# One layer of a pooling and RG-LRU backbone on eight cores: modulation weights taken as moving data, mix steps taken earlier, FFN up weights cast to bf16 in memory ahead of their use

### What is the reference?

```python
m = silu(cond) @ w_mod + b_mod                 # (1024) @ (1024 x 6144), for c and for c_ctx
sh1, sc1, ga1, sh2, sc2, ga2 = split(m, 6)
h  = rmsnorm(x, g_pre_mix) * (1 + sc1) + sh1   # also of ctx
u_pool, u_lru, u_gate, g_pool, g_lru = split(h @ w_in)
y_pool = grouped_matmul(window_means(u_pool) - u_pool) * pool_scale   # windows 2, 4, 8, 16
y_lru  = (scan_forward + scan_backward) * gelu(u_gate)
mix = (sigmoid(g_pool) * (y_pool @ w_proj_pool) + sigmoid(g_lru) * (y_lru @ w_proj_lru)) @ w_out
x  = x + ga1 * rmsnorm(mix, g_post_mix)
g, u = split((rmsnorm(x, g_pre_ffn) * (1 + sc2) + sh2) @ w_up)
f  = (gelu(depthwise_conv3x3(g)) * u) @ w_down
x  = x + ga2 * rmsnorm(f, g_post_ffn)
```

### Which lines change?

The weights of the first 40 modulation pieces are laid out anew: a piece is now two stretches of 512 outputs by 128 inputs, and the weights are the moving operand, while the two conditioning columns are stationary. Four pieces make a row of 512 outputs (two partitions, one for each condition). ScalarE copies the row to SBUF and four small f32 matmuls with the identity turn it into columns. The last 8 pieces keep the old form. The loads of the first 16 pieces are single, in eight slots, and all but the first eight stand behind the first group of x.

In the merge, `mix(i)` and `tr(i)` come earlier; the multiplication by the gain row now reads PSUM first (`gain1`, `gain2`) and no longer waits for the reciprocal root; the scale by it moves into the addition (`resid1`, `resid2`). ScalarE does three and VectorE five of the eight shift-and-scale tiles of each group (before four and four). The two gain vectors are transposed on TensorE before they are stored. In recurrent blocks 0 to 5, GpSimd issues four transfers each that cast `wup` from f32 to a bf16 tensor `wupS`, memory to memory; the FFN loads read it.

```diff
+    wupS = nc.dram_tensor("wupS", [24, 128, 2048], BF16, kind="Internal").ap()
-        wmb = [cp.f(2048) for _ in range(4)]
+        wmb = [cp.f(1024) for _ in range(8)]
-        MIXAT = {0: 0, 2: 1, 3: 2, 5: 3, 6: 4, 8: 5, 9: 6, 11: 7, 12: 8, 14: 9}
-        TRAT = {m + 4: i for m, i in MIXAT.items() if m < 12}
+        MIXAT = {0: 0, 1: 1, 3: 2, 4: 3, 6: 4, 7: 5, 9: 6, 10: 7, 11: 8, 13: 9}
+        TRAT = {m + 3: i for m, i in MIXAT.items() if m < 13}
...
+            def row_piece(i, w, out):
+                for k in R2:
+                    m = e.matmul(out[0:2, 0:512], cond[:, 4 * (i % 4) + 2 * k:4 * (i % 4) + 2 * k + 2], w[:, 512 * k:512 * k + 512],
+                                 start=i % 4 + k == 0, stop=i % 4 + k == 4)
+                done(m, ("piece", i))
+            def columns(q, row, out):
+                e.wait_ge(*s_row[q])
+                for j in R4:
+                    m = e.matmul(out[:, 2 * j:2 * j + 2], row[0:2, 128 * j:128 * j + 128], ident[0:2, 0:2], start=True, stop=True)
+                done(m, ("cols", q))
...
-            for q in N8:
-                e.wait_ge(*d_wm[q % 4][q])
-                for j in R2:
-                    modulate(2 * q + j, wmb[q % 4][:, 1024 * j:1024 * j + 1024], out[:, 4 * q + 2 * j:4 * q + 2 * j + 2])
+            for q in R4:
+                out = hold(s_row[q], 4 + q % 2)
+                for i in range(4 * q, 4 * q + 4):
+                    e.wait_ge(*d_wm[i % 8][i])
+                    row_piece(i, wmb[i % 8], out)
+                if q:
+                    columns(q - 1, modrow[:, 512 * q - 512:512 * q], cols[:, 8 * q - 8:8 * q])
+            columns(3, modrow[:, 1536:2048], cols[:, 24:32])
...
-            tr(8)
+            tr(9)
             e.wait_ge(*s_hf[8, 7])
             fg(0)
...
+            def gain1(i):
+                e.wait_ge(*s_sq1[i])
...
+                e.tensor_tensor(out=yn[i % 3], in0=psum[:, 6 * 512:8 * 512], in1=GGb, op=ALU.mult).then_inc(*s_y.tick(i))
...
+                e.scalar_tensor_tensor(out=xt[i % 3], in0=yn[i % 3], scalar=rs[:, i:i + 1], in1=xt[i % 3],
+                                       op0=ALU.mult, op1=ALU.add).then_inc(*s_x1.tick(i))
...
                 if n < 6:
                     load_c1(n + 2)
+                    for k in range(4 * n, 4 * n + 4):
+                        e.dma_start(out=wupS[k], in_=wup[k]).then_inc(*d_wupS.tick(k))
...
-                e.dma_start(out=wgb[u % 3], in_=wup[u % 24][:, 0:1024]).then_inc(*d_wg[u % 3].tick(u))
+                e.dma_start(out=wgb[u % 3], in_=wupS[u % 24][:, 0:1024]).then_inc(*d_wg[u % 3].tick(u))
...
             e.wait_ge(*s_ylru.last)
             e.dma_start(out=wo3, in_=wout.rearrange("k p n -> p k n")).then_inc(*d_wo.tick(0))
+            e.wait_ge(*d_wupS.last)
             for u in range(3):
                 load_wg(u)
```

More of the change, by code:

```diff
@@ L277, in build_program @@
         d_vecs, d_ident, d_cc, d_cn1 = [count(n, [0], 16) for n in ("d_vecs", "d_ident", "d_cc", "d_cn1")]
-        d_wm = [count("d_wm%d" % i, range(i, 8, 4), 16) for i in R4]
+        d_wm = [count("d_wm%d" % i, range(i, 16, 8), 16) for i in N8]
         d_xa = [count("d_xa%d" % g, range(XG[g][1]), 16) for g in range(5)]
@@ L297, in build_program @@
         d_wu = [count("d_wu%d" % i, range(i, 48, 3), 16) for i in range(3)]
+        d_wupS = count("d_wupS", range(24), 16)
         d_wdn = count("d_wdn", range(24), 16)
@@ L308, in build_program @@
         s_sqA = count("s_sqA", range(18))
-        s_h = count("s_h", [(g, c) for g in R4 for c in range(0, 8, 2)] + [(4, c) for c in N8])
+        s_h = count("s_h", [(g, c) for g in R4 for c in (0, 3, 6)] + [(4, c) for c in N8])
         s_xnc = count("s_xnc", R2)
-        s_modA = count("s_modA", range(6))
+        s_row = count("s_row", range(10))
+        s_modA = count("s_modA", [*NCH, "ga2"])
+        s_gt = count("s_gt", R2)
         s_upool = count("s_upool", [(b, p) for b in BO for p in R2])
@@ L332, in build_program @@
         s_xn = count("s_xn", N16)
-        s_hv = count("s_hv", [(g, c) for g in R4 for c in range(1, 8, 2)])
+        s_hv = count("s_hv", [(g, c) for g in R4 for c in (1, 2, 4, 5, 7)])
         s_cn1 = count("s_cn1", [0])
@@ L393, in turn @@
                 for c in N8:
-                    by = s_hv[g, c] if c % 2 and g < 4 else s_h[g, c]
+                    by = s_hv[g, c] if c % 3 and g < 4 else s_h[g, c]
                     out = open_bank(("h", g, c), by, c % 4)
@@ L407, in hold, with done @@
                 return ps[b]
+            def done(m, key):
+                m.then_inc(pe_done, 1)
+                full[key] = len(full) + 1
             def modulate(i, w, out):
@@ L428, in mods, with mod_columns @@
                 b = mod_bank[q] = 4 * (pa[0] % 2)
-                out = hold(s_modA[q], b)
-                for j, i in enumerate(MB[q]):
+                out = hold(s_row[q], b)
+                for i in range(4 * q, 4 * q + 4):
                     e.wait_ge(*d_ms[(i - 16) % 5][i])
-                    modulate(i, ms_slots[(i - 16) % 5], out[:, 2 * j:2 * j + 2])
+                    row_piece(i, ms_slots[(i - 16) % 5], out)
+            def mod_columns(q):
+                columns(q, sgA, hold(s_modA[q], mod_bank[q] + 1))
             def pool_mix(g):
@@ L447, in pe @@
             e.wait_ge(*s_silu[0])
-            out = hold(s_der["bc"], 7)
-            for q in N8:
-                e.wait_ge(*d_wm[q % 4][q])
-                for j in R2:
-                    modulate(2 * q + j, wmb[q % 4][:, 1024 * j:1024 * j + 1024], out[:, 4 * q + 2 * j:4 * q + 2 * j + 2])
-            e.wait_ge(*d_ident[0])
+            e.wait_ge(*d_ident[0])
+            cols = hold(s_der["bc"], 6)
+            for q in R4:
+                out = hold(s_row[q], 4 + q % 2)
+                for i in range(4 * q, 4 * q + 4):
+                    e.wait_ge(*d_wm[i % 8][i])
[3 more added lines that the diff above has]
+            columns(3, modrow[:, 1536:2048], cols[:, 24:32])
             turn(0)
@@ L476, in pe @@
             pool_mix(3)
-            mods(2)
+            mods(6)
             project_pool("u", 4, R4)
+            mod_columns(6)
             project_pool("zg", 4, R4)
-            mods(3)
+            mods(7)
             project_pool("u", 5, R4)
+            mod_columns(7)
             pool_mix(2)
             project_pool("zg", 5, R4)
-            mods(4)
+            mods(8)
             project_pool("u", 6, R4)
+            mod_columns(8)
             project_pool("zg", 6, R4)
+            mods(9)
             project_pool("u", 7, R4)
+            mod_columns(9)
             pool_mix(1)
@@ L539, in merge1p, with turn_gain @@
                 m.then_inc(pe_done, 1)
+            def turn_gain(k, gain, b):
+                out = hold(s_gt[k], b)
+                done(e.transpose(out[0:8, 0:128], gain, ident), ("gain", k))
             for c in N8:
@@ L562, in pe @@
                 merge1p(n, 1)
+                if n == 2:
+                    e.wait_ge(*s_der["GG1"])
+                    turn_gain(0, GG1, 6)
                 if n < 7:
@@ L688, in pe @@
                     modulate(28 + u, mg_slots[(u - 12) % 3], out[:, 2 * (u - 12):2 * (u - 12) + 2])
+                if u == 24:
+                    e.wait_ge(*s_der["GG2"])
+                    turn_gain(1, GG2, 5)
                 v = u - 26
@@ L732, in hidden1 @@
                 e.wait_ge(*s_der["A1c" if g == 4 else "A1"])
-                for c in N8 if g == 4 else range(0, 8, 2):
+                for c in N8 if g == 4 else (0, 3, 6):
                     b = filled(("h", g, c))
@@ L738, in hidden1, with row_in, gain_in @@
                         e.activation(out=hc[:, c, :], in_=b[:, 0:CT], func=AF.Identity, bias=modc[:, c:c + 1], scale=A1c[:, c:c + 1]).then_inc(*s_h.tick((g, c)))
-            def mod_in(q):
-                lo, n = MB[q][0], len(MB[q])
-                e.wait_ge(pe_done, full["mod", MB[q][-1]])
-                e.activation(out=modx[:, lo:lo + n], in_=ps[mod_bank[q]][:, 0:2 * n:2], func=AF.Identity).then_inc(*s_modA.tick(q))
+            def row_in(q):
+                e.wait_ge(pe_done, full["piece", 4 * q + 3])
+                if q > 4:
+                    e.wait_ge(pe_done, full["cols", q - 1])
+                dst, b = (modrow[:, 512 * q:512 * q + 512], 4 + q % 2) if q < 4 else (sgA, mod_bank[q])
+                e.activation(out=dst[0:2], in_=ps[b][0:2, 0:512], func=AF.Identity).then_inc(*s_row.tick(q))
+            def mod_in(q):
+                e.wait_ge(pe_done, full["cols", q])
+                e.activation(out=modx[:, 4 * q:4 * q + 4], in_=ps[mod_bank[q] + 1][:, 0:8:2], func=AF.Identity).then_inc(*s_modA.tick(q))
+            def gain_in(k, b):
+                e.wait_ge(pe_done, full["gain", k])
+                if k:
+                    e.wait_ge(*d_ggS[0])
+                e.activation(out=gt[0:8], in_=ps[b][0:8, 0:128], func=AF.Identity).then_inc(*s_gt.tick(k))
             def pool_in(i):
@@ L774, in pool_out @@
```

(105 more changed lines are left out.)

76 lines of the change are left out of this document (41 added, 35 removed).

### What does the profiler show before the change?

The page is one execution under the profiler, slowest core; times in us unless marked ns, Lnnn a source line. Parts: engine busy times, 40 slices in busy tenths (PEclk is TensorE's granted clock), DMA queues, the critical chain, the costliest instruction groups (busy, mean ns, idle before and its releaser), DMA issues.

```text
span 1474.7 us, 18375 instructions; the slowest of 8 cores (1453.7 to 1474.7 us)
## 1 busy us (share of the span) xinstructions
PE 1284.2 (87%) x6224; PEld 660.0 (45%) x6224; DVE 1058.8 (72%) x821; ACT 623.2 (42%) x811; POOL 192.7 (13%) x336
## 2 busy tenths in 40 slices
PE   6969999998879887799887886799779999986797
PEld 6946666543324333244433443345334444432343
DVE  1249974635867888844344899999998999999522
ACT  1262122249968998522435555333332333332010
POOL 1011301200000010100112343211011111100000
PEclk9988877999989999899998998999999999999899
DMA  9915743332563234692333446677373434341032
GB/s 265 302 42 125 172 121 101 79 86 42 95 56 89 77 88 108 135 244 70 95 129 121 87 114 125 97 128 144 42 86 41 100 72 99 72 100 22 24 105 86
DMA packets 60827, 154.26 MB, mean 105 GB/s; under 512 B 8512, under 2 KB 9920, under 8 KB 58688
## 3 DMA queue, kind: packets, MB, share of 16 engines
q0 software_dynamic: 27680, 49.82, 24.3%
q1 hardware_dynamic: 33056, 103.27, 22.0%
HBM read 169.30 MB, written 33.56 MB: 138 GB/s over the span
## 4 chain that ended last, share of the span: by engine, by line
PE 61%; issue 16%; DVE 10%; ACT 8%; DMA 3%; POOL 0%; DVEq 0%; SPq 0%; ACTq 0%; POOLq 0%
PE psum L386 14%; PE psum L655 11%; PE psum L412 8%; PE psum L632 6%; PE psum L647 6%; DVE arena L1181 6%; PE psum L614 3%; PE psum L604 2%; PE psum L507 2%; PE psum L538 2%; PE psum L518 2%; PE psum L527 2%; ACT arena L935 2%; DMA t1S<-arena 1%; PE psum L397 1%
## 5 line engine op out<-in xcount | busy, mean ns | idle before, releaser
L1181 DVE SCALAR_TENSOR_TENSOR arena<-arena 128x1024 f32<-128x1024 f32 x384 | 464.2, 1276 | 8.4 <-ACT arena L955 7.9
L386 PE MATMUL psum<-arena 128*128 128x512 bf16 x1024 | 249.0, 398 | 7.6 <-ACT arena L869 5.7
L632 PE MATMUL psum<-arena 128*128 128x512 bf16 x768 | 193.8, 410 | 56.3 <-ACT arena L946 53.7
L647 PE MATMUL psum<-arena 128*128 128x512 bf16 x768 | 179.3, 388 | 14.6 <-DVE arena L1193 14.5
L655 PE MATMUL psum<-arena 128*128 128x512 bf16 x768 | 168.5, 379 | 1.6 <-DVE arena L1193 1.6
L386 PEld LDWEIGHTS psum<-arena 128*128 128x128 bf16 x1024 | 103.6, 103 | 137.6 <-issue 35.4
L632 PEld LDWEIGHTS psum<-arena 128*128 128x128 bf16 x768 | 77.9, 104 | 164.8 <-issue 94.2
L412 PE MATMUL psum<-arena 128*128 128x2 f32 x768 | 133.2, 310 | 12.9 <-DMA arena<-wmod 12.9
L412 PEld LDWEIGHTS psum<-arena 128*128 128x128 f32 x768 | 134.4, 276 | 14.7 <-issue 12.9
L960 ACT ACTIVATE arena<-arena 128x1024 f32<-128x1024 f32 x48 | 50.8, 1058 | 181.9 <-DVE arena L1181 181.9
L955 ACT ACTIVATE arena<-arena 128x1024 f32<-128x1024 f32 x48 | 59.6, 1241 | 140.9 <-DVE arena L1193 140.7
(11 more groups left out here) (113 smaller groups left out, 1504.4 us busy)
## 6 DMA issues: line engine op xcount, KB each, us to landing
arena<-wup POOLq DMA_DIRECT2D x96, 256.0 KB, 5.2
arena<-xtok SPq DMA_DIRECT2D x32, 512.0 KB, 10.7
arena<-wmod SPq DMA_DIRECT2D x32, 512.0 KB, 7.4
arena<-win POOLq DMA_DIRECT2D x40, 256.0 KB, 5.4
arena<-wmod SPq DMA_DIRECT2D x8, 1024.0 KB, 14.3
gelS<-arena SPq DMA_DIRECT2D x8, 1024.0 KB, 8.1
arena<-gelS SPq DMA_DIRECT2D x8, 1024.0 KB, 5.3
t1S<-arena SPq DMA_DIRECT2D x32, 256.0 KB, 2.0
```

Source lines behind the costliest of these rows:

```text
L386: i = e.matmul(out, wt[:, k * 128:(k + 1) * 128], src[:, k, :], start=k == 0, stop=k == 7)
L632: m = e.matmul(rows(out, 128), wgb[u % 3][:, k * 128:(k + 1) * 128], hf4[:, t0 + 4 * p:t0 + 4 * p + 4, k, :], start=k == 0, stop=k == 7)
L647: m = e.matmul(rows(out, 128), wub[u % 3][:, k * 128:(k + 1) * 128], hf4[:, t0 + 4 * p:t0 + 4 * p + 4, k, :], start=k == 0, stop=k == 7)
L1181: e.scalar_tensor_tensor(out=acc3s[u % 3], in0=gp3s[u % 3][:, dy:dy + 16, dx:dx + 64], scalar=V("ffn_conv_w", t * 24 + j), in1=acc3s[u % 3 ...
```

### What were the times without the change?

| | |
|---|---|
| measured | 1474.25 us median of 3 (1471.0 to 1474.46) |
| profiled execution: its own time, and its span | 1476.28 us, 1474.7 us |
| spans of the 8 cores | 1453.7 to 1474.7 us |
| PE busy | 1284.2 us (87%) |
| VectorE (DVE) busy | 1058.8 us (72%), of it 464.2 in the 384 tap instructions of the FFN (L1181) |
| ScalarE (ACT) busy | 623.2 us (42%) |
| GpSimd (POOL) busy | 192.7 us (13%) |
| HBM | 169.30 MB read, 33.56 MB written |
| loads of the FFN up weights | 96, 256.0 KB each, median 5.2 us from issue to landing |

### Did it help?

New time over old: 0.9876, so faster.

The changed kernel takes 1453.52 us (median of 4 runs, 1453.35 to 1461.29) against 1474.36 us before (median of 4): ratio 0.9876, 95% interval 0.984 to 0.9912, about 21 us less. The sum had asked for 27 us; the time lies in the range, but the profile shows that three terms of the sum were far off and cancelled.

What follows compares the result with a forecast made beforehand. The prediction took TensorE's modulation to bound the start and TensorE the pool stage, with VectorE's taps setting the later pace. Sum: 1474 - 13 - 10 - 4 - 1 + 1 = 1447 us, range 1430 to 1464.

Steps and rivals of the forecast that it cites:

- Queues have room, 1 us lost: Recurrent blocks: the copies add 36 MB of traffic where queues have room, costing 1 us.
- unlikely way to 1485 us: Wide f32 matmuls at half clock gain nothing or lose 10 us, copies delay recurrent loads and stores; slower given 0.06.
- The modulation at the start, 13 us: Start: 32 wide matmuls take 29 us, landing sets the end near 52 us instead of 68 to 71; 13 us kept.
- as if at 1.2 GHz: Start: early narrow pieces take 0.43 us per f32 block, twice the last eight's 0.23, as if at 1.2 GHz.
- The pool stage, 10 us: Pool stage, TensorE busy throughout: modulation pieces 16 to 39 fall from 64 to about 54 us, 10 us less.
- Between merge and FFN, 4 us: Moving tile 8's hidden state and transposes into the merge, with mix banks freed sooner, brings 4 us.
- halved weight loads change nothing in the FFN: After the merge-to-FFN passage VectorE's taps set the pace, so halved weight loads change nothing.
- The tail, 1 us: End of the kernel: the tail gives 1 us.

### Why was the prediction right on the total and wrong on its parts?

**The main cause of the outcome.** The new form of the modulation and the new order of the merge win 65 us: without the copies the kernel took 1414.98 us, on a chip where the kernel before took 1479.67. With the merge order, gain products and loads of before put back as well it took 1442.5, so the new order and what goes with it hold 27 us of the 65, and the new modulation, with the gain vector stored transposed, the other 37. Four copies issued together in each of six recurrent blocks take two thirds of it back, 39 us by the times (1453.52 against 1414.98) and 45 by the ratios to the kernel before (0.9876 against 0.957). The same copies, each held until a store to t1S had landed, leave the kernel at 1413.56 us, so the loss is the burst's, not the traffic's. That the total came so near the forecast is luck: a loss forecast at 1 us and measured at 38 in the profiled cores met gains that were forecast at 14 us in pool stage and merge and measured at 43.

**"Queues have room, 1 us lost": this step failed.** The forecast took the recurrent blocks to have room for 36 MB more, and gave no row for it. The mean DMA share there was indeed low, 0.39, but a mean says nothing on what a small transfer meets at its moment. The blocks grew from 293.8 to 331.7 us, with 31% of their chain in stores to t1S that land 18 to 24 us after issue; before, the median store landed after 2.0. VectorE has two buffers for these products, which come 6 to 17 us apart, so a store may take some 11.6 us before the next product but one waits for it. With the copies paced the longest store took 10.3 us and VectorE never waited; with the burst it took 24.0 and VectorE waited 59.1 us in all. The copies run on GpSimd's queue and the stores on SyncE's, and that did not keep them apart. This agrees with the Trainium skill, "DMA: Bandwidth & Descriptors", section "Issuing engines are not separate DMA queues", by which transfers from all issuing engines share 16 DMA engines and interleave there; the 24.0 us for a 256 KB store behind four copies is this case's number for it. The prediction named a delay of the blocks' stores by the copies, but only within its unlikely way to 1485 us.

**The modulation at the start, 13 us: the matmuls were sized rightly, their path was not.** One wide f32 matmul was put at 0.9 us and took 0.93 (29.8 / 32), and TensorE turned to x 14.5 us earlier. But the last tile of x lands at 67.0 us instead of 68.5, and the last transpose was only 7.0 us earlier. The first piece also waits for the identity until 19.4 us, because the changed kernel puts that wait ahead of the pieces; the forecast had them begin at 12.9 us. The remark that the early narrow matmuls ran "as if at 1.2 GHz" was right, against a stage row that gives a granted clock of 1.00: the profile's record of the clock begins at 73.4 us, and the same f32 transposes take 421 ns a record up to 73.0 us and 273 from 73.8. TensorE was busy without a gap from 12.9 to 67.5 us and stayed at the lower level. That is also where the gain comes from. A narrow piece cost 3.4 us at that level (54.7 / 16), but 1.84 in the last eight pieces (14.7 / 8), where a record takes 246 ns instead of 353; a wide piece costs 1.76 (2 matmuls of 0.88 us) and 0.26 for its column turns. By this estimate the two forms cost about the same at 2.4 GHz, and the wide form wins because it gets the clock. No run holds the clock equal for both.

**The pool stage, 10 us: right in direction, less than half in size.** It fell from 208.4 to 183.7 us, 24.7 us (22 between the medians of the eight cores). The modulation itself took 42.2 us where 50 were reckoned (48 at 1.04), because the sum kept the granted clock of before. The clock rose to 1.00 once the narrow f32 matmuls had gone, and the untouched projections fell from 115.6 to 105.8 us with it. With the modulation changed and copies and merge order as before, the stage took the same 183.8 us at clock 1.00, so neither has a part in it.

On the weight loads the Trainium skill, "TensorE: Matmul & The Clock Gate", section "LDWEIGHTS (loading the stationary operand)", puts the cost by the number of columns; the bf16 loads of the pool stage come near its figure (98 ns a load after the change, 105 before, for 128 columns; an estimate from the page gives 107), while the f32 loads of the narrow pieces took 192 ns a record in the last eight pieces and 333 at the start, two records each.

**Between merge and FFN, 4 us: too small by a wide margin.** The merge took 166.1 us instead of 184.8, and the stretch to the first down projection 313.3 instead of 319.2. Without the copies and with the merge order, the gain products and the x and t1 loads of before, the kernel took 1442.5 us; with the new ones 1415.0. The forecast looked only at the last tile's chain, while the order of `mix`, the earlier freed PSUM banks and the earlier t1 loads can act on every round: the waits of VectorE for loads from t1S fell from 53.4 to 22.8 us between these two kernels. Which of the three brings how much was not taken apart. That halved weight loads change nothing in the FFN held: its two parts took 314.0 and 344.2 us with f32 weights and 313.7 and 344.2 with bf16 ones (medians of the eight cores, the latter with the copies paced).

**The store of the gain vector, not in the sum.** Before, the slowest core's recurrent blocks took 293.8 us. Three cores, on which VectorE waited 8.3 to 10.9 us for stores to t1S, took 291.0 to 293.8, the other five 281.1 to 284.9. On the slowest core that wait is for a 256 KB store issued 0.4 us ahead of the gain vector's element-wise one, which took 21.07 us. With the vector stored transposed and no copies VectorE never waits there, and all eight cores take 284.5 to 287.7 us. So 6 us or more of the slowest core's gain go with this small change; no run isolates it.

**The tail, 1 us:** from the last matmul to the end 8.4 us before, 7.4 after, as forecast.

### What carries over to other kernels?

Before putting prefetch traffic into a stage with a low mean DMA share, look for small transfers whose buffers are reused within a few microseconds, and pace the bulk transfers against them: here pacing alone was worth 40 us at the same bytes (46 by the ratios). Then ask whether the prefetch is worth having: paced, the copies brought nothing that could be told from the kernel without them. Where a matmul has a few useful columns, try the large operand as the moving one, and judge it by the clock that each form gets: here the wide form would save little at an equal clock, by estimate, and saved much because it brought TensorE, and the untouched matmuls around it, to full speed. Do not read a granted clock of 1.00 at the start of a profile before checking the length of one instruction against a later one. Price a change stage by stage at cuts set by the same events, and over all cores: the slowest core showed a difference of 9 us in the merge where the medians of the eight show 1.6. A total that comes out near the forecast can hide errors of 37 us one way and 15 us twice the other way.

### What did the runs show of the hardware that was not expected?

- Four memory-to-memory casts of 1 MB read and 0.5 MB written each, issued together, land after a median of 17.8 us; issued one by one, after 8.2 us. A 256 KB store on another queue behind the four takes up to 24.0 us; without copies the median is 2.1 us and the longest 9.1.
- A 256 KB store issued 0.4 us ahead of a store of 1024 single elements of 4 bytes on the same queue takes 21.07 us, and the one issued 5.4 us behind it 17.5; with four copies beside them, one issued 5.4 us behind takes 47.31 us.
- TensorE, busy without a gap, stayed at 1.2 GHz from 12.9 to 67.5 us with narrow f32 matmuls alone (353 ns a record, 246 in a later stretch), and was granted 0.67 of full speed (1.2 and 2.4 GHz mixed) in 200 to 240 us with narrow ones among bf16 projections. With f32 matmuls of 512 columns it was at 2.4 GHz from 23 us at the start, and at 1.00 in the whole pool stage.
